# The 32-row sample tile moves from last to third of five tiles in the output projection, the second norm and the router's logits

**Profiler page.** How to read it: one execution, slowest core, us unless ns; L and a number is a source line. 1 busy time by engine, 2 the same in 40 slices (tenths; PEclk the granted TensorE clock), 3 DMA queues, 4 the chain that set the end, 5 groups by cost and what they waited for, 6 DMA issues and landing times. The chain is left out here.

```text
span 1935.0 us, 34604 instructions
## 1 busy us (share of the span) xinstructions
PE 1719.6 (89%) x13666; PEld 942.8 (49%) x13666; DVE 575.5 (30%) x1596; ACT 489.1 (25%) x1044; POOL 170.5 (9%) x222
## 2 busy tenths in 40 slices
PE   6999988888896999999599999789888969999991
PEld 3457775664444333333244777566644443333330
DVE  2205626434224211110231253463431251111104
ACT  2013325564411000001111232455542101000012
POOL 1000002201000000000200000130020000000002
PEclk9999989999896999999799999898998969999995
DMA  8422019998744699999842200698898248999994
GB/s 277 156 74 61 6 45 325 299 323 294 258 176 166 228 369 389 401 396 390 291 150 83 95 1 23 208 305 290 291 307 293 77 165 316 399 391 396 383 358 160
DMA packets 215108, 465.08 MB, mean 240 GB/s; under 512 B 23137, under 2 KB 23138, under 8 KB 214946
## 3 DMA queue, kind: packets, MB, share of 16 engines
q1 hardware_dynamic: 197810, 402.40, 58.6%
q0 software_dynamic: 17136, 60.43, 8.2%
HBM read 429.10 MB, written 33.69 MB: 239 GB/s over the span
## 5 line engine op out<-in xcount | busy, mean ns | idle before, releaser
L950 PE MATMUL bank<-wslots,heads 128*32 128x512 f32 (+1 forms) x1568 | 314.6, 607 | 11.4 <-DVE heads L1674 5.5
L659 PE MATMUL bank<-xT,wslots 128*128 128x272 f32 x1024 | 241.8, 393 | 1.5 <-ACT heads L1217 0.8
L659 PEld LDWEIGHTS bank<-xT,wslots 128*128 128x128 f32 x1024 | 191.6, 190 | 40.7 <-issue 3.2
L950 PE MATMUL bank<-hgrn,heads 128*32 128x512 f32 (+1 forms) x736 | 197.2, 593 | 0.0
L700 PE MATMUL bank<-cst,wslots 128*128 128x128 f32 x1024 | 163.2, 287 | 19.1 <-ACT wslots L1267 6.3
L613 PE MATMUL bank<-wslots,xT 128*128 128x512 f32 x384 | 173.2, 605 | 5.2 <-DMA wslots<-in_w_in 3.6
L974 PE MATMUL bank<-wslots,temps 128*32 128x512 f32 (+1 forms) x768 | 169.7, 594 | 0.0
L950 PEld LDWEIGHTS bank<-wslots,heads 128*32 128x32 f32 (+1 forms) x1568 | 91.0, 119 | 159.6 <-issue 152.9
L700 PEld LDWEIGHTS bank<-cst,wslots 128*128 128x128 f32 x1024 | 115.5, 144 | 48.0 <-issue 36.8
L974 PE MATMUL bank<-hgrn,temps 128*64 128x512 f32 (+1 forms) x288 | 127.2, 594 | 1.6 <-DMA wslots<-in_w_down 0.9
L1826 DVE TENSOR_TENSOR temps<-temps,bank 128x512 f32<-128x512 f32 x26 | 17.9, 687 | 366.9 <-PE bank L950 366.9
(11 more groups left out here) (306 smaller groups left out, 2041.3 us busy)
## 6 DMA issues: line engine op xcount, KB each, us to landing
wslots<-in_cache_k SPq DMA_DIRECT2D x256, 256.0 KB, 4.5
wslots<-in_cache_v SPq DMA_DIRECT2D x256, 256.0 KB, 4.5
wslots<-in_w_gate SPq DMA_DIRECT2D x22, 2048.0 KB, 15.0
wslots<-in_w_up SPq DMA_DIRECT2D x20, 2048.0 KB, 16.5
wslots<-in_w_down SPq DMA_DIRECT2D x20, 2048.0 KB, 15.5
wslots<-in_w_in SPq DMA_DIRECT2D x14, 2048.0 KB, 9.9
hgrn<-in_w_up SPq DMA_DIRECT2D x12, 2048.0 KB, 16.1
hgrn<-in_w_down SPq DMA_DIRECT2D x10, 2048.0 KB, 13.7
```

Source lines behind the costliest of these rows:

```text
L659: x = mm(bank[6 + g % 2][:, 0:HALF], w[:, c, h * P:(h + 1) * P], xT[:, c, half * HALF:(half + 1) * HALF], start=(c == 0), stop=(c == DC - 1))
L950: x = mm(bank[2 + k][a:z, :], xeT[T_ % 2][:, c, a:z], weights((what, l, e), DC)[:, c, :], start=(c == 0), stop=(c == DC - 1))
```

**Old kernel.**

| what | value |
|---|---|
| median of 3 runs | 1936.3 us (1931.23 to 1942.03) |
| the profiled execution's own time | 1936.65 us |
| its span in the profile | 1935.0 us |
| TensorE matmul busy | 1719.6 us, 89% |
| VectorE busy | 575.5 us, 30% |
| ScalarE busy | 489.1 us, 25% |
| mean granted TensorE clock | 0.939 |
| DMA over the span | 239 GB/s |

**Computes.**

```python
def trunk_layer(h, ...):
    ...                                   # norm, input projection, recurrence heads, attention heads
    o = jnp.concatenate([oh.reshape(b, t, HG_OUT), od.reshape(b, t, DA_OUT)], axis=-1).astype(h.dtype)
    h = h + o @ w_o                       # output projection, 1024 x 1024, and residual
    h = h + hier_moe(rms_norm(h, ffn_norm_w), w_r1, b_r1, w_r2, b_r2, w_gate, w_up, w_down)

def hier_moe(xn, w_r1, b_r1, w_r2, b_r2, w_gate, w_up, w_down):
    xt = xn.reshape(-1, d)
    lg1 = xt @ w_r1 + b_r1                # 4 group logits
    lg2 = xt @ w_r2 + b_r2                # 16 expert logits
    ...                                   # best group, its best two of four experts, gates
    for e in range(N_EXPERTS):
        h = jax.nn.silu(xt @ w_gate[e]) * (xt @ w_up[e])
        y = y + (h * gates[:, e:e + 1]) @ w_down[e]
```

**Patch.** A new function gives the tile at each of the five places: in the second norm of a layer (odd `m`) the order is 0, 1, 4, 2, 3. The pipeline steps, the signals and the buffers are counted by place; the rows, the columns and the residual go by tile. `out_parts` and the copies of its result come two places earlier. The condition under which the slots of `w_o` are loaded again now names the last place (`NT - 1` instead of `PT - 1`).

```diff
+def tile_at(m, p):
+
+    return (0, 1, PT, 2, 3)[p] if m % 2 else p
...
             if what == "out":
-                return wo_ps, 10 * l + 2 * (PT - 1) + j + 1
+                return wo_ps, 10 * l + 2 * (NT - 1) + j + 1
...
             def norm_turn(m, i):
-                r = rows(i)
+                r = rows(tile_at(m, i))
...
             def out_proj(l, n):
-                i, s = n // 2, n % 2
+                i, s = tile_at(1, n // 2), n % 2
...
             def logits(l, i):
-                n = NT * l + i
+                n, t = NT * l + i, tile_at(1, i)
...
-                    x = mm(bank[4 + i % 2][0:rows(i), 0:NG + NE], xT[:, c, tok(i)], wr[:, l, c, :], start=(c == 0), stop=(c == DC - 1))
+                    x = mm(bank[4 + i % 2][0:rows(t), 0:NG + NE], xT[:, c, tok(t)], wr[:, l, c, :], start=(c == 0), stop=(c == DC - 1))
...
                 for i in range(NT + 2):
-                    if i == PT - 1:
+                    if i == 1:
                         out_parts(l)
...
             def norm_roots(m):
                 for i in range(NT):
-                    r = rows(i)
-                    if m % 2 and i == PT - 1:
+                    t = tile_at(m, i)
+                    r = rows(t)
+                    if m % 2 and i == 1:
...
             def norm_tile(m, i):
-                r = rows(i)
+                t = tile_at(m, i)
+                r = rows(t)
```

More of the change, by code:

```diff
@@ L1133, in norm_roots @@
                         act.wait_ge(moe_add, 10 * (m // 2 - 1) + 2 * i + 2)
-                    link(A(junk[0:r, :], hid[0:r, i, :], ACT.Square, accum_out=ssq[0:r, i:i + 1]))
-                    A(rt[0:r, i:i + 1], ssq[0:r, i:i + 1], ACT.Sqrt, bias=con("eps")[0:r, :], scale=1.0 / D).then_inc(rt_ok, 1)
+                    link(A(junk[0:r, :], hid[0:r, t, :], ACT.Square, accum_out=ssq[0:r, t:t + 1]))
+                    A(rt[0:r, t:t + 1], ssq[0:r, t:t + 1], ACT.Sqrt, bias=con("eps")[0:r, :], scale=1.0 / D).then_inc(rt_ok, 1)
             def sample_root(l):
@@ L1341, in norm_tile @@
             def norm_tile(m, i):
-                r = rows(i)
+                t = tile_at(m, i)
+                r = rows(t)
                 dve.wait_ge(rt_ok, NT * m + i + 1)
-                link(V.reciprocal(rs[0:r, i:i + 1], rt[0:r, i:i + 1]))
+                link(V.reciprocal(rs[0:r, t:t + 1], rt[0:r, t:t + 1]))
                 if m < 2 * L:
@@ L1349, in norm_tile @@
                             dve.wait_ge(xn_st, 16 * (NT * (m // 2) + i - 1))
-                    link(V.tensor_scalar(xn[i % 2][0:r, :], hid[0:r, i, :], rs[0:r, i:i + 1], None, ALU.mult), xn_ok)
+                    link(V.tensor_scalar(xn[i % 2][0:r, :], hid[0:r, t, :], rs[0:r, t:t + 1], None, ALU.mult), xn_ok)
             def norm_out(m, i):
-                r = rows(i)
+                t = tile_at(m, i)
+                r = rows(t)
                 wcol = (m // 2) if m % 2 == 0 else L + m // 2
@@ L1356, in norm_out @@
                     dve.wait_ge(xt_ps, 2 * (NT * m + i) + j + 1)
-                    link(V.tensor_tensor(xT[:, 4 * j:4 * j + 4, tok(i)], bank[j][:, :].rearrange("p (c n) -> p c n", c=4)[:, :, 0:r],
+                    link(V.tensor_tensor(xT[:, 4 * j:4 * j + 4, tok(t)], bank[j][:, :].rearrange("p (c n) -> p c n", c=4)[:, :, 0:r],
                                     nw[:, wcol, 4 * j:4 * j + 4].unsqueeze(2).to_broadcast([P, 4, r]), ALU.mult), xt_ok)
@@ L1590, in logits_out @@
             def logits_out(l, i):
-                r = rows(i)
+                t = tile_at(1, i)
+                r = rows(t)
                 dve.wait_ge(lg_ps, NT * l + i + 1)
-                link(V.tensor_tensor(lg[0:r, i, :], bank[4 + i % 2][0:r, 0:NG + NE], brt[0:r, l, :], ALU.add), lg_ok)
+                link(V.tensor_tensor(lg[0:r, t, :], bank[4 + i % 2][0:r, 0:NG + NE], brt[0:r, l, :], ALU.add), lg_ok)
             def route(l):
@@ L1799, in _ @@
                     if i < NT:
+                        t = tile_at(1, i)
+                        r = rows(t)
                         for k in range(2):
-                            r = rows(i)
                             dve.wait_ge(wo_ps, 10 * l + 2 * i + k + 1)
-                            hh_ = hid[0:r, i, k * WB:(k + 1) * WB]
+                            hh_ = hid[0:r, t, k * WB:(k + 1) * WB]
                             link(V.tensor_tensor(hh_, hh_, bank[2 + k][0:r, :], ALU.add), wo_add)
@@ L1943, in _ @@
                         pool.wait_ge(xn_st, 16 * (NT * l + i))
-                    G.dma_start(xn_d[tok(i), :], xn[i % 2][0:r, :]).then_inc(xn_st, 16)
+                    G.dma_start(xn_d[tok(t), :], xn[i % 2][0:r, :]).then_inc(xn_st, 16)
                 pool.wait_ge(xn_st, 16 * NT * (l + 1))
```

**Forecast.** One chain was taken to set the pace: TensorE almost gapless until tile 3's projection, then the exposed tail before routing. Net 6.7 - 5.6, some 1 us per layer, 2 us in all: 1934.5 us, range 1927 to 1942.

**Outcome.** Run time stayed within half a per cent, up by 0.46%.

The changed kernel is slower: 1942.12 us in the median of 20 runs (1934.17 to 1949.82) against 1931.40 us for 20 runs of the kernel before (1925.35 to 1942.03), a ratio of 1.0046 with a 95% interval of 1.003 to 1.0062. That is about 9 us (5.8 to 12); the two medians lie 10.7 us apart, a quotient of 1.0056, which is inside the interval. The prediction had said 1934.5 us and a gain of about 2 us.

What follows compares the result with a forecast made beforehand.

Steps and rivals of the forecast that it cites:

- the tail behind the last full tile's projection: From the end of tile 3's projection to the last logits' addition: claimed exposed, 16.1 us before; routing waits for its end.
- 4.6 us of TensorE work: Ahead of tile 3's projection: sample's sums 1.90 us, its turn about 0.8, one more set of logits 1.86, formerly in the tail.
- the new stall behind the second tile: On TensorE: 2.9 us of turn and sums cover 3.5 us until scaling, and logits wait for VectorE; about 1 us.
- the tail shrinks from 16.1 to 9.4 us: Behind tile 3's projection: scaled rows at 3.5 us, turned tile written by about 5.0, then two logits sets and last addition.
- Its 2.3 us for one set: In the tail behind tile 3's projection: upper end of the 1.9 to 2.3 us claimed for each of two logits sets.
- two terms of 6.7 and 5.6 us: Each layer: 6.7 us off the tail, 5.6 given back by work moved ahead (4.6) and new stall (about 1).
- later loads into the projection's slots: Weight loads into the projection's slots: claimed to start some 5 us later, but well before they are used.
- The named way to a slower end: Stalls in the middle lower the granted clock; one 14 us projection per layer at half speed, about 1962 us; slower chance 0.06.

**Why the prediction was wrong.**

The forecast was a gain of 1 us for each layer, a total of 1934.5 us; measured was a loss of 0.46%, about 9 us, and a median of 1942.12 us. That the forecast total lies only 7.6 us below it is luck: it was counted from a median of three runs, 1936.3 us, and 20 runs of the kernel before have 1931.4. The stage around the change, from the first projection matmul to the routing's first matmul, grew from 86.3 to 90.1 us in layer 0 and from 86.4 to 89.5 us in layer 1. The main cause: the new order puts 6.8 us in front of the end of the last full tile's projection, and shortens the tail behind it by 3.0 us only, from 16.1 to 13.1 (layer 0). About half of the stage's loss lies in VectorE's order of work, for which TensorE's turns wait at their PSUM banks: with VectorE writing the turned tile before it scales the next, the changed kernel took 1930.7 us, 0.9992 of the kernel before, and its stage fell from 90.1 and 89.5 us to 85.6 and 85.7. Of this gain 2.0 and 1.6 us come from the two turns that now start earlier, and most of the rest came because more of the tail then ran before TensorE's clock fell. The other half is left when both kernels have that order: the kernel before then needs 83.8 us in both layers, 1.8 us less than the changed one, where with the old order it was 3.8 and 3.2. This half is shown by the stages alone; in the whole the two kernels with that order, 0.9992 and 0.9991 of the kernel before, cannot be told apart.

Point by point:

- That the tail behind the last full tile's projection sets the start of the routing, and that the experts follow that start: right for their start. Layer 1's first wait for weights moved by 3.6 us with it and stayed 18 us long. That their end follows by as much is not shown by the profiles, in which the experts' own length varies by some us (330.5 us before and 326.4 after in layer 1); the longer medians fit it, the two shorter stages named below do not.
- That 4.6 us of TensorE work come in front of that projection (the sample's sums, its turn, one set of logits): right in size. By the starts of the rows, less the stall, they took 1.90 + 0.61 + 1.80 = 4.3 us.
- That the new stall behind the second tile costs about 1 us: too low, it was 1.9 us in layer 0 and 1.5 in layer 1, and 0.2 us more inside the turn. The step counted only the chain until the second tile's rows are scaled, 3.5 us behind its projection (3.9 in the trace of layer 0). The turn started 4.7 us behind it, because it writes the banks that still hold the first tile, and VectorE empties them only after the scaling. With that order reversed the turn started after 3.6 us and the stall was 0.7 us.
- That the tail shrinks from 16.1 to 9.4 us: wrong, and the largest error. It shrank to 13.1, which is 3.7 us more than forecast. Three things were missed. The last turn also waited for the bank (it started 4.4 us after the projection, not 3.5). Behind the idle gap of 2.75 us the granted clock went from 1.00 to 0.50, and the turn took 1.75 us instead of 1.04. And the last two sets of logits took 6.85 us, where the forecast had 3.8 to 4.6; this is the largest part, some 2.6 of the 3.7 us. Its 2.3 us for one set is half of a row of 4.52 us for two sets at half clock, but of these two one was the sample's, whose 32 rows cost 0.68 us at full clock against 1.86 for a full tile. A full tile at half clock costs 3.4 us, and with the new order both sets of the tail are full tiles. With TensorE's gap filled by matmuls whose result is not used, the clock stayed at 1.00, the two sets took 3.72 us and layer 1's stage was 86.4 us, as in the kernel before; the whole went from 1.0046 to 1.0018 (0.9998 to 1.0037).
- That 1 us of gain in each layer remains from two terms of 6.7 and 5.6 us: a difference of two large numbers, each known to a microsecond or worse. Errors of 3.7 and 1.2 us in them (layer 0), both to the same side, turned its sign.
- That later loads into the projection's slots cost nothing: right as far as tested. With the kernel before and only these loads held back to 4.6 us behind the projection the time was 0.9998 (0.9981 to 1.0015) of the kernel before.
- The named way to a slower end, a projection in the middle at half clock: it happens, but smaller than said. The forecast had a whole projection at half clock in each layer, 1962 us. In the profiles of the changed kernel and of two variants that kept the stall in the middle, the clock fell behind it in two of six layers, at most with 1.5 us more for the logits and 1.8 us for the projection. In the profile of the changed kernel itself it did not. The Trainium skill, "TensorE: Matmul & The Clock Gate", section "HAM oscillation — how this bites in real kernels", describes bursts of matmuls that begin at the lower clock after a wait for DMA. The trace agrees in kind, in those two layers and in the tail, behind shorter waits. The 7 us of the two stages lie inside the interval of the whole (5.8 to 12 us) without such a fall; how often it adds to them is not known from six layers.

What stays open: two runs that made the stage shorter than that of the kernel before (TensorE's gap filled in the kernel before, 4.2 us less; VectorE's new order in it, 5.1 us less) measured 1.0004 (0.9989 to 1.0020) and 0.9991 (0.9975 to 1.0007). Their stage gains would give 0.9978 and 0.9974. The lengthenings of the stage agree with the whole within its interval; of these shortenings the first does not, and the second lies just outside. No run shows the reason. In their profiles the experts took 328.4 to 329.7 us, no longer than in the kernel before (329.3 and 330.5).

**What to carry to other kernels.**

Moving a short tile off the end of a pipeline exchanges its own short tail for that of a full tile, and takes away the cover of the tile behind which it is put: count what each step's output buffer still holds and who empties it, not only when its input is ready. A duration taken from a row of several sets may mix shapes and clocks; read the shapes apart before using half of it. Where the forecast is a small difference of two large terms, the chances belong on both sides of zero.

**What the runs showed of the hardware that was not expected.**

- TensorE's clock fell around short idle gaps: behind 2.75 us of idle in the tail the granted clock was 0.50, and still with the gap cut to 1.05 us by a set of logits, and in the kernel before with VectorE's new order at 0.66 us; with 2.84 us of unused wide matmuls in the gap it stayed at 1.00. In the middle, between long projections, it fell behind a stall of 1.9 us in two of three profiles, and never behind stalls of 1.5 us (three profiles) and 0.7 us (two layers of one). So the length of the gap alone does not decide. The work around the gap in the tail is short turns and logits; whether that work or the idle time lowers the clock, no run separates.
- For logits with 20 columns the rows of the tile count: 16 matmuls took 1.86 us on a 128-row tile and 0.68 us on a 32-row tile at full clock. The weight load has 128 columns in the one and 32 in the other, as the shape in the row shows.
